# Up-projection of a ConvFFN: two column segments in adjacent PSUM banks, one epilogue operation for both

### What does this kernel compute?

```python
def causal_dwconv(x, buf, w, b):
    k = w.shape[0]
    s = x.shape[1]
    xp = jnp.concatenate([buf.astype(x.dtype), x], axis=1)
    y = xp[:, 0:s] * w[0]
    for j in range(1, k):
        y = y + xp[:, j:j + s] * w[j]
    y = y + b
    new_buf = xp[:, xp.shape[1] - (k - 1):]
    return y, new_buf.astype(buf.dtype)
...
    h2 = rmsnorm(x, norm2_g)
    u = jnp.einsum('bsd,df->bsf', h2, ffn_up)
    uc, new_ffn_buf = causal_dwconv(u, ffn_buf, ffn_conv_w, ffn_conv_b)
    gate = uc[..., :D_FF]
    val = uc[..., D_FF:]
    x = x + jnp.einsum('bsf,fd->bsd', jax.nn.gelu(gate) * val, ffn_down)
```

### Which lines change?

Gate banks of both segments are now adjacent in one PSUM tensor, and so are the value banks. All four matmul groups of a pair come first; then one eviction, one operation per tap, one gelu and one product each cover both segments. The accumulators are twice as wide and two in number instead of four. The first segment of group 0 reads two zero history columns like the others.

```diff
--- before.py
+++ after.py
@@ -218,14 +218,21 @@
         pwb_T, pws_T, pwn_T = T(pwb), T(pws), T(pwn)
         arena_t = sb("arena", [128, ARENA_WORDS])
 
-        banks_t = [es.enter_context(nc.psum_tensor("ps%d" % i, [128, 512], F32)) for i in range(8)]
-        banks = [T(b, excl=True) for b in banks_t]
+        ps_t = es.enter_context(nc.psum_tensor("ps", [128, 8, 512], F32))
+        banks = [T(ps_t[:, i, :], excl=True) for i in range(8)]
         bank_rr = [0]
 
         def newbank():
             b = banks[bank_rr[0] % 8]
             bank_rr[0] += 1
             return b
+
+        def newbank_pair():
+            if bank_rr[0] % 2:
+                bank_rr[0] += 1
+            i = bank_rr[0] % 8
+            bank_rr[0] += 2
+            return i, banks[i], banks[i + 1]
 
         stat_i = [0]
 
@@ -310,10 +317,10 @@
         NST = 3
         upb = [cf.bf16([128, 2, 8, 256]) for _ in range(NST)]
         upb_T = [T(u) for u in upb]
-        NACC = 4
-        accA = [cf.f32([128, 2, 384]) for _ in range(NACC)]
-        accT = [(T(a[:, 0, :]), T(a[:, 1, :])) for a in accA]
-        gbuf = [T(cf.f32([128, 384])) for _ in range(NACC)]
+        NACC = 2
+        accA = [cf.f32([128, 2, 2, 384]) for _ in range(NACC)]
+        accT = [(T(a[:, 0, :, :]), T(a[:, 1, :, :])) for a in accA]
+        gbuf = [T(cf.f32([128, 2, 384])) for _ in range(NACC)]
         acc_rr = [0]
         uexts = [T(cf.f32([128, 2, NS, 2 + LS])) for _ in range(1)]
         uext_halves = (T(uexts[0].ap[:, 0, :, :]), T(uexts[0].ap[:, 1, :, :]))
@@ -694,53 +701,58 @@
 
         def up_pair(gi, pr, stg, j, segs_p, has_s, nt_p, first_group, last_group, on_last_mm=None):
             cg, cv = pr, 24 + pr
-            for si, (c0, L) in enumerate(segs_p):
-                hist = 0 if (first_group and si == 0) else 2
-                N = L + hist
+            L = segs_p[0][1]
+            N = L + 2
+            ig, bg0, bg1 = newbank_pair()
+            iv, bv0, bv1 = newbank_pair()
+            bks = {0: (bg0, bg1), 1: (bv0, bv1)}
+            ib = {0: ig, 1: iv}
+            all_tiles = list(range(0, (2 * L) // 128))
+            for si, (c0, L_) in enumerate(segs_p):
                 tiles = list(range(c0 // 128, (c0 + L) // 128))
-                bg, bv = newbank(), newbank()
                 rd = [h2Tb[t] for t in tiles] + [upb_T[stg]]
-                if hist:
-                    rd.append(h2T_hist if c0 == 0 else h2Tb[c0 // 128 - 1])
-                for gv, bk in ((0, bg), (1, bv)):
-                    def mm(e, gv=gv, bk=bk, N=N, c0=c0, hist=hist, L=L):
+                rd.append(h2T_hist if c0 == 0 else h2Tb[c0 // 128 - 1])
+                for gv in (0, 1):
+                    bk = bks[gv][si]
+
+                    def mm(e, gv=gv, bk=bk, c0=c0, N=N, L=L):
                         ins = None
                         for kc in range(8):
                             ins = e.matmul(bk.ap[:, 0:N], lhsT=upb[stg][:, gv, kc, j * 128:(j + 1) * 128],
-                                           rhs=h2T_t[:, kc, 2 + c0 - hist: 2 + c0 + L], start=(kc == 0), stop=(kc == 7))
+                                           rhs=h2T_t[:, kc, c0: 2 + c0 + L], start=(kc == 0), stop=(kc == 7))
                         return ins
                     P.op("pe", mm, reads=rd, writes=[bk])
-                if on_last_mm is not None and not has_s and si == len(segs_p) - 1:
-                    on_last_mm()
-                k_ = acc_rr[0] % NACC
-                acc_rr[0] += 1
-                acc = accA[k_]
-                aT = accT[k_]
-                gb = gbuf[k_]
-                for gv, bk, ch in ((0, bg, cg), (1, bv, cv)):
-                    a_ = acc[:, gv, 0:L]
-                    P.op("act", act_fn(a_, bk.ap[:, hist:hist + L], AF.Identity, scale=vcol(V_FCW, 2 * 48 + ch),
-                                       bias=vcol(V_FCB, ch)), reads=[bk, vecs], writes=[aT[gv]])
-                for tap, sh in ((1, 1), (0, 2)):
-                    for gv, bk, ch in ((0, bg, cg), (1, bv, cv)):
-                        if hist:
-                            o_, i_ = acc[:, gv, 0:L], bk.ap[:, hist - sh: hist - sh + L]
-                        else:
-                            o_, i_ = acc[:, gv, sh:L], bk.ap[:, 0:L - sh]
-                        P.op("dve", lambda e, o_=o_, i_=i_, tap=tap, ch=ch: e.scalar_tensor_tensor(
-                            out=o_, in0=i_, scalar=vcol(V_FCW, tap * 48 + ch), in1=o_, op0=ALU.mult, op1=ALU.add),
-                            reads=[bk, vecs], writes=[aT[gv]])
-                if last_group and si == len(segs_p) - 1:
-                    for gv, bk, ch in ((0, bg, cg), (1, bv, cv)):
-                        P.op("act", act_fn(offn_t[:, ch, 0, :], bk.ap[:, N - 2:N], AF.Copy), reads=[bk], writes=[offn])
-                flush_tail()
-
-                def tail(gb=gb, acc=acc, aT=aT, c0=c0, L=L, tiles=tiles):
-                    P.op("act", act_fn(gb.ap[:, 0:L], acc[:, 0, 0:L], AF.Gelu_apprx_tanh), reads=[aT[0]], writes=[gb])
-                    P.op("dve", lambda e: e.tensor_tensor(
-                        out=actT_a[:, pr, c0:c0 + L], in0=gb.ap[:, 0:L], in1=acc[:, 1, 0:L], op=ALU.mult),
-                        reads=[gb, aT[1]], writes=[actTb[t] for t in tiles])
-                tail_pending.append(tail)
+            if on_last_mm is not None and not has_s:
+                on_last_mm()
+            k_ = acc_rr[0] % NACC
+            acc_rr[0] += 1
+            acc = accA[k_]
+            aT = accT[k_]
+            gb = gbuf[k_]
+            for gv, ch in ((0, cg), (1, cv)):
+                P.op("act", act_fn(acc[:, gv, :, 0:L], ps_t[:, ib[gv]:ib[gv] + 2, 2:2 + L], AF.Identity,
+                                   scale=vcol(V_FCW, 2 * 48 + ch), bias=vcol(V_FCB, ch)),
+                     reads=list(bks[gv]) + [vecs], writes=[aT[gv]])
+            for tap, sh in ((1, 1), (0, 2)):
+                for gv, ch in ((0, cg), (1, cv)):
+                    o_ = acc[:, gv, :, 0:L]
+                    i_ = ps_t[:, ib[gv]:ib[gv] + 2, 2 - sh:2 - sh + L]
+                    P.op("dve", lambda e, o_=o_, i_=i_, tap=tap, ch=ch: e.scalar_tensor_tensor(
+                        out=o_, in0=i_, scalar=vcol(V_FCW, tap * 48 + ch), in1=o_, op0=ALU.mult, op1=ALU.add),
+                        reads=list(bks[gv]) + [vecs], writes=[aT[gv]])
+            if last_group:
+                for gv, ch in ((0, cg), (1, cv)):
+                    bk = bks[gv][1]
+                    P.op("act", act_fn(offn_t[:, ch, 0, :], bk.ap[:, N - 2:N], AF.Copy), reads=[bk], writes=[offn])
+            flush_tail()
+
+            def tail(gb=gb, acc=acc, aT=aT, L=L, all_tiles=all_tiles):
+                P.op("act", act_fn(gb.ap[:, :, 0:L], acc[:, 0, :, 0:L], AF.Gelu_apprx_tanh), reads=[aT[0]], writes=[gb])
+                P.op("dve", lambda e: e.tensor_tensor(
+                    out=actT_a[:, pr, 0:2 * L].rearrange("p (s l) -> p s l", s=2), in0=gb.ap[:, :, 0:L],
+                    in1=acc[:, 1, :, 0:L], op=ALU.mult),
+                    reads=[gb, aT[1]], writes=[actTb[t] for t in all_tiles])
+            tail_pending.append(tail)
             if has_s:
                 c0 = nt_p * 128
                 L = NS * LS
@@ -749,9 +761,10 @@
                 ue = uexts[0]
                 k_ = acc_rr[0] % NACC
                 acc_rr[0] += 1
-                acc = accA[k_]
+                acc = accA[k_][:, :, 0, :]
                 aT = accT[k_]
-                gb = gbuf[k_]
+                gb = T(gbuf[k_].ap[:, 0, :])
+                gb_full = gbuf[k_]
                 for gv, bk in ((0, bg), (1, bv)):
                     def mm(e, gv=gv, bk=bk, c0=c0, L=L):
                         ins = None
@@ -780,11 +793,11 @@
                     P.op("act", act_fn(offn_t[:, ch, 1:17, :], ue.ap[:, gv, :, LS:LS + 2], AF.Copy), reads=[ueT[gv]], writes=[offn])
                 flush_tail()
 
-                def tail(gb=gb, acc=acc, aT=aT, c0=c0, L=L, t=t):
-                    P.op("act", act_fn(gb.ap[:, 0:L], acc[:, 0, 0:L], AF.Gelu_apprx_tanh), reads=[aT[0]], writes=[gb])
+                def tail(gb=gb, gb_full=gb_full, acc=acc, aT=aT, c0=c0, L=L, t=t):
+                    P.op("act", act_fn(gb.ap[:, 0:L], acc[:, 0, 0:L], AF.Gelu_apprx_tanh), reads=[aT[0]], writes=[gb_full])
                     P.op("dve", lambda e: e.tensor_tensor(
                         out=actT_a[:, pr, c0:c0 + L], in0=gb.ap[:, 0:L], in1=acc[:, 1, 0:L], op=ALU.mult),
-                        reads=[gb, aT[1]], writes=[actTb[t]])
+                        reads=[gb_full, aT[1]], writes=[actTb[t]])
                 tail_pending.append(tail)
 
         def down_final(gi, t, yrow0):
```

### What did one profiled run look like?

The page is one execution under the profiler, slowest core; times in us unless marked ns, Lnnn a source line. Parts: engine busy times, 40 slices in busy tenths (PEclk is TensorE's granted clock), DMA queues, the critical chain, the costliest instruction groups (busy, mean ns, idle before and its releaser), DMA issues.

```text
span 1150.4 us, 17848 instructions; the slowest of 8 cores (1126.8 to 1150.4 us)
## 1 busy us (share of the span) xinstructions
PE 820.5 (71%) x4992; PEld 475.8 (41%) x5018; DVE 621.0 (54%) x1357; ACT 566.4 (49%) x1235; POOL 159.3 (14%) x251
## 2 busy tenths in 40 slices
PE   1188459978789785757978879967435666666595
PEld 1044225544434343323544444446312554445342
DVE  4035537977742223465987772233655377777621
ACT  5046535655433636724655442656523466666510
POOL 1202211111200000330111110001201011111000
PEclk9999788999889987878999999988767799999898
DMA  6760174888964250045799877250007388776002
GB/s 187 106 104 1 19 92 61 124 119 120 135 106 126 91 111 1 1 57 73 92 132 125 109 103 174 94 127 1 1 1 92 56 111 111 102 105 107 2 37 107
DMA packets 103424, 98.39 MB, mean 86 GB/s; under 512 B 4896, under 2 KB 85280, under 8 KB 103328
## 3 DMA queue, kind: packets, MB, share of 16 engines
q0 software_dynamic: 95984, 72.66, 45.5%
q1 hardware_dynamic: 7344, 24.59, 6.3%
HBM read 159.47 MB, written 10.41 MB: 148 GB/s over the span
## 4 chain that ended last, share of the span: by engine, by line
PE 34%; DMA 27%; ACT 14%; issue 12%; DVE 9%; POOL 3%; ACTq 1%; DVEq 0%; SPq 0%; POOLq 0%
DMA sb_arena<-ffn_up 22%; PE ps L797 16%; ACT sb_arena L325 12%; PE ps L709 9%; PE ps L466 7%; DVE sb_arena L730 3%; DVE sb_arena L611 2%; DMA sb_arena<-w_in 2%; POOL sb_arena L954 2%; DMA sb_wa_bd<-wa 2%; DVE sb_arena L601 1%; PE ps L648 1%; ACT L325 1%; ACT sb_offn L325 1%; DMA sb_stpool<-stpool 1%
## 5 line engine op out<-in xcount | busy, mean ns | idle before, releaser
L709 PE MATMUL ps<-sb_h2T,sb_arena 128*128 128x386 bf16 (+2 forms) x2304 | 364.7, 317 | 105.9 <-ACT sb_arena L325 47.0
L325 ACT ACTIVATE sb_arena<-ps,sb_vecs 128x384 f32<-128x384 f32 (+3 forms) x476 | 261.0, 559 | 232.8 <-PE ps L709 154.2
L730 DVE SCALAR_TENSOR_TENSOR sb_arena<-ps,sb_vecs,sb_arena 128x384 f32<-128x384 f32 (+3 forms) x576 | 294.7, 565 | 83.5 <-ACT sb_arena L325 82.5
L709 PEld LDWEIGHTS ps<-sb_h2T,sb_arena 128*128 128x128 bf16 x2304 | 223.7, 99 | 243.9 <-issue 139.9
L797 PE MATMUL ps<-sb_arena 128*128 128x512 bf16 x799 | 180.1, 386 | 17.5 <-DVE sb_h2T L898 8.5
L325 ACT ACTIVATE sb_arena<-sb_X 128x1024 f32<-128x1024 f32 (+1 forms) x51 | 53.7, 1053 | 212.0 <-DVE sb_X L802 121.4
L466 PE MATMUL ps<-sb_arena 128*128 128x384 bf16 (+4 forms) x672 | 104.7, 324 | 54.4 <-DMA sb_arena<-w_in 25.2
L797 PEld LDWEIGHTS ps<-sb_arena 128*128 128x128 bf16 x816 | 80.9, 99 | 114.9 <-issue 23.7
L954 POOL DMA_DIRECT2D sb_arena<-ffn_up x72 | 64.2, 892 | 427.4 <-DMA sb_arena<-ffn_up 325.6
L466 PEld LDWEIGHTS ps<-sb_arena 128*128 128x128 bf16 x672 | 67.2, 107 | 91.4 <-issue 64.8
L325 ACT ACTIVATE sb_arena<-sb_arena 128x384 f32<-128x384 f32 (+2 forms) x196 | 86.5, 451 | 2.3 <-DVE sb_arena L730 2.0
(11 more groups left out here) (85 smaller groups left out, 555.3 us busy)
## 6 DMA issues: line engine op xcount, KB each, us to landing
sb_arena<-ffn_up POOLq DMA_DIRECT2D x72, 512.0 KB, 8.4
sb_arena<-ffn_down POOLq DMA_DIRECT2D x36, 512.0 KB, 10.1
sb_arena<-w_in POOLq DMA_DIRECT2D x6, 1536.0 KB, 16.9
y<-sb_arena SPq DMA_DIRECT2D x17, 512.0 KB, 3.2
sb_X<-xp SPq DMA_DIRECT2D x16, 512.0 KB, 5.5
sb_arena<-w_out POOLq DMA_DIRECT2D x3, 2048.0 KB, 16.0
sb_grep<-g2r SPq DMA_DIRECT2D x3, 512.0 KB, 3.3
sb_grep<-gfr SPq DMA_DIRECT2D x3, 512.0 KB, 4.4
```

Source lines behind the costliest of these rows:

```text
L325: return lambda e: e.activation(out=out, in_=in_, func=func, **kw)
L709: ins = e.matmul(bk.ap[:, 0:N], lhsT=upb[stg][:, gv, kc, j * 128:(j + 1) * 128], rhs=h2T_t[:, kc, 2 + c0 - hist: 2 + c0 + L], start=(kc == ...
L730: P.op("dve", lambda e, o_=o_, i_=i_, tap=tap, ch=ch: e.scalar_tensor_tensor(out=o_, in0=i_, scalar=vcol(V_FCW, tap * 48 + ch), in1=o_, op ...
```

### What were the times without the change?

| what | value |
|---|---|
| time, median of 2 runs | 1153.58 us (1152.64 to 1154.53) |
| profiled execution: its own time | 1151.94 us |
| profiled execution: span of its slowest core | 1150.4 us |
| span over the 8 cores | 1126.8 to 1150.4 us |
| PE busy | 820.5 us (71%) |
| DVE busy | 621.0 us (54%) |
| ACT busy | 566.4 us (49%) |
| up-projection of group 0, 1, 2, by eye | 173 to 320, 526 to 676, 896 to 1076 us |
| up-projection matmuls (L709) | 364.7 us, idle before them 105.9 us |
| conv taps on DVE (L730) | 294.7 us x576 |

### What did the forecast say?

TensorE matmuls and weight transfers were taken to bound groups 0 and 1, a repeating ScalarE and VectorE cycle group 2. Later down-projections (+5.6 us) and shorter turns (-3.6 us) summed to +2 us: 1155 us, range 1139 to 1169.

### Did it help?

The kernel now needs 0.54% more time.

The changed kernel takes 1160.7 us (median of 14 runs) against 1153.74 us (13 runs) on the same chips. The ratio to the kernel before is 1.0054, 95% interval 1.0036 to 1.0072: 6.2 us slower (4.2 to 8.3), which is clear of the noise and a little over half a per cent. Some executions of every kernel run with the cores of one die at a lower clock and take several per cent longer; ratios here compare only the others, so they differ a little from the quotient of the medians. The profiled execution took 1161.66 us, 9.7 us more than the profiled one of before (1151.94).

A forecast was written before the change was run, and what follows sets the result against it.

The forecast's parts named there:

- the first term: Ends of groups 0 and 1: the first down-projection waits about 2.8 us longer in each, +5.6 us together.
- the second term: Group 2: the repeating ScalarE and VectorE work per channel pair shortens to 7.45 us, 24 x 0.15 = 3.6 us less.
- The drain of groups 0 and 1: End of each group: last pair's halves come out together, a 768-wide operation takes 0.94 us, down-projection about 2.8 us later.
- The drain of group 2: End of group 2: no term in the forecast, which only put the first segment's gelu behind the sample work each turn.
- The turn in group 2: Each channel pair in group 2: 7.45 us, taps 0.7 us less but later start and accumulator waits, 0.15 us saved.
- The rivals: Group 2: gelu, product and next eviction serialise, turn 8.7 us, +26 us, 1180 us; chance 0.09 of over 2% slower.
- A second rival: Group 2, raised only after the forecast: TensorE drops to a lower clock, waiting once for 3 us per pair; no chance given.

### Why was the prediction nearly right, and where its sum was off?

Forecast was 1155 us, a little slower than before, as a sum of two terms: the down-projections of groups 0 and 1 start later (+5.6 us), and each turn of group 2, that is each channel pair, gets a little shorter (-3.6 us). The kernel took 1160.7 against 1153.74 us, ratio 1.0054. In the profiled runs the first term came out at +6.6 us, with the mechanism that was forecast; the second came out at +3.3 us, with the opposite sign. A stated range of 1139 to 1169 us is wide enough to hold both signs, so that the time lies in it says little for the second term.

**The main cause is the end of each group's up-projection.** Up to there the up-projections took as long as before, within the 8 to 10 us by which the cores of one execution differ. At the end VectorE has more left to do, and the down-projection needs it. With both segments fused, the first tap of a pair can only start when a wide eviction is done, the product of a pair is issued behind the taps of the next, and the product of the first half of the tokens no longer comes out ahead of the second: at the end of group 1 VectorE worked 6.0 us beyond the last matmul instead of 3.5 us, on every core. While TensorE or the weights set the pace no such cost shows; at the end of the group it is paid in full. The wait from the last up-projection matmul to the first down-projection matmul (the drain) grew from 4.6 to 7.4 us in group 0 and from 3.9 to 7.7 us in group 1. With the last two of 24 pairs given one epilogue per segment again, and the other 22 still fused, the ratio fell from 1.0054 to 1.0015 (0.9993 to 1.0037), which can't be told from the time before. In that run the drain was 4.2 to 5.1 us in the ten ends of groups where TensorE had waited 1.8 to 5.5 us in front of the last stage, so that VectorE caught up, and 6.8 to 7.4 us in the four where it had waited at most 0.1 us.

**The drain of groups 0 and 1** was forecast 2.8 us longer each, from a wide operation of 0.94 us. The wide operation measured 0.96 us, and the drains grew by 2.9 and 3.7 us. The product that the first down-projection matmul needs ended 3.1 us after the last up-projection matmul before and 6.1 and 6.0 us after it now, +3.0 us in both groups; the rest, -0.2 and +0.8 us, lies between that product and the matmul. In the changed kernel it is, as forecast, the last pair's epilogue that holds the end: on the profiled core VectorE stood idle for 0.38 and 0.33 us before that pair's first tap. But undoing the change for that pair alone is not enough. With only the last pair split the drains were still 6.8 and 6.7 us, because VectorE, busy with the fused pair before, reached the last pair only as its matmuls ended (319.50 against 319.60 us).

**The drain of group 2 was left out**, and that was the step that failed. The forecast named the move of the product behind the sample segment as a cost within the turn and not what it does at the end of the group. Before, the products of the prompt segments were finished before the sample segment, and the down-projection started while the sample taps still ran: on the mean of eight cores 1.4 us ahead of the last pair's copy of the sample segment's conv state. Fused, the prompt's product is issued behind the sample taps, and the down-projection starts 2.2 us behind that copy. That is +3.6 us.

**The turn in group 2** was forecast 0.15 us shorter, 3.6 us over 24 pairs. An undisturbed turn did take 7.50 us (forecast 7.45). But the mean of the last 22 turns went from 7.633 to 7.600 us only, 0.7 us in all, since some turns are late by 0.2 to 0.5 us. The first pair and its turn took 0.4 us more. The shortening is no larger than what differs between two kernels that both leave group 2 unfused: with groups 0 and 1 alone fused, the mean turn of group 2 was 7.58 us. VectorE's operations of a pair in groups 0 and 1 went from 5.56 to 4.8 us, 14% less and not about a tenth; there nothing waited for it.

**The rivals.** That the two wide accumulators would serialise the turn to 8.7 us did not happen: the mean stayed at 7.6 us. A second rival came up in the trace: TensorE's waits in group 2, 2.2 us per turn in both kernels, came in two pieces of up to 1.9 us before and come in one after, of 2.8 to 3.4 us in about every second turn and 0.9 to 1.5 us in the others, and its granted clock falls from 1.00 to 0.90 in that stage (910 to 1060 us); in the 5 us from 920 us on, around the longest wait of 4.1 us, it was 0.52, which is close to the lower level of 1.2 GHz. With eight more matmuls per pair to fill that wait, the clock rose to 0.94, but the time stayed (ratio 1.0072). With the last two pairs of each group split, the clock stayed at 0.90 to 0.92 and group 2 took 185.8 us, no longer than the 186.2 us before. The matmuls mostly have slack there. Only in about one turn per core did ScalarE wait for them in the changed kernel, 0.3 to 0.6 us in turns of 7.9 to 8.3 us, which comes to 0.5 us per core; in the kernel before, and with the matmuls added, it never waited as long as 0.3 us for one. So the lower clock is not the main cause of the loss.

**Where the saved work went:** VectorE's busy time fell from 621.0 to 585.3 us, ScalarE's from 566.4 to 519.7 us. In groups 0 and 1 the weights' transfers and 10.6 us of matmuls per stage set the pace, so none of it was on the path. The Trainium skill, "Perfetto Trace Analysis", section "Optimizing Scalar/DVE Operations", says that grouping operations can raise throughput if the engine is saturated, and that where it is not saturated but makes others wait, breaking instructions up may let work end sooner. These runs agree on the second: fused, the down-projection of group 1 started 3.7 us later, and with the last stage broken up again 2.3 us of that came back. On the first they say nothing, since VectorE was busy for 54% of the time.

**Left open:** with group 2 alone fused that stage took 4.7 us more than before, 1.4 us more than in the fully fused kernel, because its turns took 7.72 instead of 7.66 us; why is not shown. In group 1, 1.1 us of the wait is there in the changed kernel and not in two others whose code for that group is the same. VectorE ended at the same 6.0 us in all three, but the first matmul followed 1.3 us behind it in the one and 0.2 us in the others; on the profiled core no transfer was running in that time. And the sum of the three places (+9.9 us) lies above the interval of the timed runs (4.2 to 8.3), while groups 0 and 1 fused alone (+6.8 us) and group 2 fused alone (+5.3 us) were timed at more than both together (+6.2 us). No run here separates these.

### What carries over to other kernels?

Before fusing small operations into wide ones, ask what each stage waits for last; if it is matmuls or weights, the saved operations earned nothing here, and the coarser grain was paid at every border where a consumer needs the last piece. Fuse in the steady part and go back to fine pieces for the last stage, early enough that the engine behind has caught up: splitting the last pair alone was too late, splitting the last two recovered most of it. That brought the kernel back to its time before (ratio 1.0015), not below it. Look also at what the fine pieces let start early, as the down-projection that overlapped the sample segment here.

### What was not expected of the hardware?

The granted clock of TensorE fell although TensorE had about as much work and as much idle time as before: in group 2, from 910 to 1060 us on all cores, 2.2 us of waits per turn in pieces of up to 1.9 us went with 0.99 to 1.00, the same 2.2 us with one wait per turn, of 2.8 to 3.4 us in about every second one, went with 0.89 to 0.91, and waits of up to 2.3 us, but for one of 3.4 us, with 0.94 to 0.95. Little of it was paid: ScalarE waited for matmuls 0.5 us per core in the changed kernel's group 2, and with the last two pairs split, group 2 took no longer than before at 0.90 to 0.92.

Some turns of group 2 are late by 0.2 to 0.5 us at the same place on all cores of a kernel, and at other places in another kernel: 7.81 and 7.91 us among turns of 7.50 us in the changed one, 8.66 us once in the one with the last stage split, at the pair where the split begins. Other late turns, of up to 8.3 us, lie at different places on different cores; there ScalarE waits for matmuls. The mean turn of a kernel lay between 7.58 and 7.72 us, 3.1 us over 23 turns, nearly as much as the gain that was forecast.
